# Windowed attention computed in sets of 256 or 512 queries in an encoder block on eight cores

## The diff under test

Mixer B's attention works in sets: 256 queries for dilations 1 and 4 (three score matmuls of 128, 128 and 256 columns side by side in one bank), eight residues of 64 queries, 512 in all, for dilation 16 (eight score matmuls in one bank). Each set has one exponential and one mask product of 512 columns, in the four 512-column buffers that mixer A uses, in place of eight buffers of 256. The value product of a 256-query set is three matmuls and its sums are two of 256 columns; a 512-query set has eight value matmuls in one output bank, one sum matmul of 512 columns in the other, and one addition from each. The constants in `cbf` grow from 832 to 1344 columns.

```diff
-        maskB = cbf[:, 384:640]
-        mask0 = cbf[:, 640:768]
-        mask2 = cbf[:, 768:832]
+        maskF = cbf[:, 256:768]
+        maskM = cbf[:, 768:1280]
+        mask2 = cbf[:, 1280:1344]
 
...
-        pbufsB = [ab(10752 + 128 * i, 10752 + 128 * (i + 1)) for i in range(8)]
...
-        def steps(n):
-            hs, g = iters[n]
-            out = []
-            idx = 0
-            for qq in range(4):
-                if g == 2:
-                    for rr in range(4):
-                        r = 4 * qq + rr
-                        out.append(("S", idx, r * 128, r * 64, 64, mask2))
-                        out.append(("C", qq, rr * 64, 64, [(r, idx, 0)], [idx]))
-                        idx += 1
-                else:
-                    kb, qb, jf, vb = (0, 0, 2 * qq, 0) if g == 0 else (qq * 384, qq * 256, 0, qq * 3)
-                    first = (qq == 0) if g == 0 else True
-                    prev = None
-                    for j in range(jf, jf + 3):
-                        if j == jf:
-                            out.append(("S", idx, kb + 128 * j, qb + 128 * j, 128, mask0 if first else maskB[:, 128:256]))
-                            up = 0
-                        elif j == jf + 2:
-                            out.append(("S", idx, kb + 128 * j, qb + 128 * (j - 1), 128, maskB[:, 0:128]))
-                        else:
-                            out.append(("S", idx, kb + 128 * j, qb + 128 * (j - 1), 256, maskB))
-                        if prev is not None:
-                            out.append(("C", qq, (j - 1 - jf) * 128, 128, [(vb + j - 1, prev[0], prev[1]), (vb + j, idx, 0)],
-                                        [prev[0]] + ([idx] if j == jf + 2 else [])))
-                        prev = (idx, up if j == jf else 128)
-                        idx += 1
-                out.append(("X", qq))
-            return out
-
...
-                for st in steps(n):
-                    if st[0] != "S":
-                        continue
-                    idx, kcol, qcol, n_, mask = st[1:]
+                kq = [("kT", n % 2), ("qT", n % 2)]
+                for qq in range(2 if g == 2 else 4):
                     b = yield from X.alloc("S")
-                    p = yield from X.alloc("pbB")
-                    MM(pb[b][:, 0:n_], kT[:, kcol:kcol + 128], qT[:, qcol:qcol + n_], True, True,
-                       [("kT", n % 2), ("qT", n % 2)], [PS(b)])
-
-                    def ex(b=b, p=p, n_=n_, mask=mask, key=(n, idx)):
-                        ACT(pbufsB[p][:, 0:n_], pb[b][:, 0:n_], AF.Exp, [PS(b)], [("pbufB", p)], scale=SCALE)
+                    p = yield from X.alloc("pb")
+                    if g == 2:
+                        for r in range(8):
+                            MM(pb[b][:, 64 * r:64 * r + 64], kT[:, (8 * qq + r) * 128:(8 * qq + r + 1) * 128],
+                               qT[:, (8 * qq + r) * 64:(8 * qq + r + 1) * 64], True, True, kq, [PS(b)], inc=(r == 7))
+                    else:
+                        kb = 256 * qq if g == 0 else 384 * qq
+                        qb = 256 * qq
+                        MM(pb[b][:, 0:128], kT[:, kb:kb + 128], qT[:, qb:qb + 128], True, True, kq, [PS(b)], inc=False)
+                        MM(pb[b][:, 128:256], kT[:, kb + 256:kb + 384], qT[:, qb + 128:qb + 256], True, True, kq, [PS(b)], inc=False)
+                        MM(pb[b][:, 256:512], kT[:, kb + 128:kb + 256], qT[:, qb:qb + 256], True, True, kq, [PS(b)])
+
+                    def ex(b=b, p=p, g=g, qq=qq, key=(n, qq)):
+                        ACT(pbufs[p], pb[b][:], AF.Exp, [PS(b)], [("pbuf", p)], scale=SCALE)
                         X.free("S", b)
                         yield
-                        TT(pbufsB[p][:, 0:n_], pbufsB[p][:, 0:n_], mask, ALU.mult, [("pbufB", p), "cbf"], [("pbufB", p)])
+                        if g == 2:
+                            pv = pbufs[p].rearrange("p (r i) -> p r i", r=8)
+                            TT(pv, pv, mask2.unsqueeze(1).to_broadcast([128, 8, 64]), ALU.mult, [("pbuf", p), "cbf"], [("pbuf", p)])
+                        else:
+                            TT(pbufs[p], pbufs[p], maskF if (g == 1 or qq == 0) else maskM, ALU.mult, [("pbuf", p), "cbf"], [("pbuf", p)])
                         X.setf(("PB",) + key, p + 1)
                         yield
...
-                sts = [s_ for s_ in steps(n) if s_[0] != "S"]
-                ob = None
-                for st in sts:
-                    if st[0] == "C":
-                        qq, ocol, n_, parts, fin = st[1:]
-                        if ob is None:
-                            ob = yield from X.alloc("O")
-                        for (vch, idx, pc) in parts:
-                            yield from ge(("PB", n, idx), 1)
-                        bufs = [X.get(("PB", n, idx)) - 1 for (vch, idx, pc) in parts]
-                        for j, (vch, idx, pc) in enumerate(parts):
-                            MM(pb[ob][:, ocol:ocol + n_], vtok[:, vch * 128:(vch + 1) * 128], pbufsB[bufs[j]][:, pc:pc + n_],
-                               (j == 0), (j == len(parts) - 1), [vkey, ("pbufB", bufs[j])], [PS(ob)])
-                        for j, (vch, idx, pc) in enumerate(parts):
-                            MM(pb[ob][:, 256 + ocol:256 + ocol + n_], ones_bf, pbufsB[bufs[j]][:, pc:pc + n_],
-                               (j == 0), (j == len(parts) - 1), ["cbf", ("pbufB", bufs[j])], [PS(ob)])
-                        for idx in fin:
-                            X.free("pbB", X.get(("PB", n, idx)) - 1)
-                        X.later(partial(at_add, 1.0 / (16 if g == 2 else 8)))
-                        yield
+                for qq in range(2 if g == 2 else 4):
+                    ob = yield from X.alloc("O")
+                    yield from ge(("PB", n, qq), 1)
+                    p = X.get(("PB", n, qq)) - 1
+                    pk = ("pbuf", p)
+                    P_ = pbufs[p]
+                    if g == 2:
+                        for r in range(8):
+                            MM(pb[ob][:, 64 * r:64 * r + 64], vtok[:, (8 * qq + r) * 128:(8 * qq + r + 1) * 128],
+                               P_[:, 64 * r:64 * r + 64], True, True, [vkey, pk], [PS(ob)], inc=(r == 7))
+                        X.later(partial(at_add, 0.25))
+                        yield
+                        lb = yield from X.alloc("O")
+                        MM(pb[lb][:], ones_bf, P_, True, True, ["cbf", pk], [PS(lb)])
+                        X.free("pb", p)
+                        X.later(partial(at_add, 0.25))
+                        yield
+                        for a, bk in ((0, ob), (1, lb)):
+                            av = UL.rearrange("p a (i r) -> p a r i", r=16)[:, a, 8 * qq:8 * qq + 8, :]
+                            TT(av, pb[bk][:].rearrange("p (r i) -> p r i", r=8), av, ALU.add, [PS(bk), "UL"], ["UL"])
+                            X.free("O", bk)
+                            yield
+                        continue
+                    vc = 2 * qq if g == 0 else 3 * qq
+                    MM(pb[ob][:, 0:256], vtok[:, (vc + 1) * 128:(vc + 2) * 128], P_[:, 256:512], True, False, [vkey, pk], [PS(ob)], inc=False)
+                    MM(pb[ob][:, 0:128], vtok[:, vc * 128:(vc + 1) * 128], P_[:, 0:128], False, False, [vkey, pk], [PS(ob)], inc=False)
+                    MM(pb[ob][:, 128:256], vtok[:, (vc + 2) * 128:(vc + 3) * 128], P_[:, 128:256], False, True, [vkey, pk], [PS(ob)], inc=False)
+                    MM(pb[ob][:, 256:512], ones_bf, P_[:, 256:512], True, False, ["cbf", pk], [PS(ob)], inc=False)
+                    MM(pb[ob][:, 256:512], ones_bf, P_[:, 0:256], False, True, ["cbf", pk], [PS(ob)])
+                    X.free("pb", p)
+                    X.later(partial(at_add, 0.25))
+                    yield
+                    src = pb[ob][:].rearrange("p (a n) -> p a n", a=2)
+                    if g == 0:
+                        yield from ge("epB", hs)
+                        CP(UL[:, :, qq * 256:(qq + 1) * 256], src, [PS(ob)], ["UL"])
                     else:
-                        qq = st[1]
-                        src = pb[ob][:].rearrange("p (a n) -> p a n", a=2)
-                        if g == 0:
-                            yield from ge("epB", hs)
-                            CP(UL[:, :, qq * 256:(qq + 1) * 256], src, [PS(ob)], ["UL"])
-                        elif g == 1:
-                            av = UL.rearrange("p a (i r) -> p a r i", r=4)[:, :, qq, :]
-                            TT(av, src, av, ALU.add, [PS(ob), "UL"], ["UL"])
-                        else:
-                            av = UL.rearrange("p a (i r) -> p a r i", r=16)[:, :, 4 * qq:4 * qq + 4, :]
-                            TT(av, src.rearrange("p a (r i) -> p a r i", r=4), av, ALU.add, [PS(ob), "UL"], ["UL"])
-                        X.free("O", ob)
-                        ob = None
-                        yield
```

(55 more changed lines are left out.)

## The program it belongs to

```python
def dilated_band_attention(q, k, v, dilation, half):
    # q/k/v (B,S,H,D); key offsets k*dilation, |k| <= half, padded keys masked
    ...
    s = jnp.einsum('brnqhe,brnkhe->brnhqk', qb, kband).astype(jnp.float32) * scale
    s = jnp.where(valid[None, None, :, None], s, -1e30)
    m = jnp.max(s, axis=-1, keepdims=True)
    p = jnp.exp(s - m)
    l = jnp.sum(p, axis=-1)
    o = jnp.einsum('brnhqk,brnkhe->brnqhe', p.astype(v.dtype), vband)
    o = o / l.transpose(0, 1, 2, 4, 3)[..., None].astype(o.dtype)
    lse = (m[..., 0] + jnp.log(l)).transpose(0, 1, 2, 4, 3)
...
def reference(...):
    h = rms_norm(x, norm_gain[l])
    proj = jnp.einsum('bsd,dc->bsc', h, w_in[l])        # 11776 columns
    # mixer A: 8 query heads, 2 key/value heads, dense attention, gate
    ya = grid_gqa_attention(qa, ka, va) * jax.nn.silu(ga)
    pa = jnp.einsum('bsc,cd->bsd', ya, w_branch_a[l])
    # mixer B: (window, dilation) = (128, 1), (512, 4), (2048, 16), 4 heads each
    for g, (window, dilation) in enumerate(B_PATTERNS):
        o_g, lse_g = dilated_band_attention(qb[:, :, g], kb[:, :, g], vb[:, :, g],
                                            dilation, window // (2 * dilation))
    wts = jax.nn.softmax(jnp.stack(lses, axis=0), axis=0)
    ob = jnp.sum(wts[..., None].astype(x.dtype) * jnp.stack(outs, axis=0), axis=0)
    yb = ob.reshape(B, S, B_WIDTH) * jax.nn.silu(gb)
    pb = jnp.einsum('bsc,cd->bsd', yb, w_branch_b[l])
    merged = (jax.nn.sigmoid(za + merge_gate_bias[l, 0]) * pa
              + jax.nn.sigmoid(zb + merge_gate_bias[l, 1]) * pb)
    x = x + jnp.einsum('bsd,de->bse', merged, w_out[l])
    return rms_norm(x, final_norm_gain)
```

## Baseline

| quantity | value |
|---|---|
| time, median of 3 runs | 1264.55 us (1264.3 to 1266.21) |
| profiled execution | 1261.92 us |
| its span on the slowest core | 1260.1 us (all cores: 1255.9 to 1260.1) |
| TensorE busy | 1189.2 us (94%) |
| ScalarE busy | 529.0 us (42%) |
| VectorE busy | 504.4 us (40%) |
| GpSimd busy | 79.3 us (6%) |
| share of the chain that ended last | PE 88%, DMA 5%, DVE 3%, ACT 2%, issue 2% |
| DMA | 102.06 MB, mean 81 GB/s |
| chain of waits, 500 to 870 us | PE 92.2%, ACT 3.3%, issue 2.2%, DVE 2.1% |
| ScalarE PSUM to bf16, mean of one, 520 to 900 us | 128 columns 282 ns, 256 columns 380 ns, 512 columns 597 ns |
| VectorE mask product, mean of one, 520 to 900 us | 64 columns 189 ns, 128 columns 219 ns, 256 columns 291 ns |
| VectorE addition from PSUM into UL, mean of one, 520 to 900 us | 946 ns |
| TensorE, 128 columns, a row of eight | 0.61 us; one alone 0.22 us |

### Profiler output for the unedited kernel

One profiled execution on the slowest core, in us unless ns is written; L12 is line 12 of the kernel. 1 busy time (PEld: TensorE's weight loads), 2 busy tenths in 40 slices (PEclk: granted clock), 3 DMA queues, 4 the chain that ended last, 5 costly groups with the idle time before them and its releaser, 6 DMA issues.

```text
span 1260.1 us, 18061 instructions; the slowest of 8 cores (1255.9 to 1260.1 us)
## 1 busy us (share of the span) xinstructions
PE 1189.2 (94%) x6156; PEld 568.7 (45%) x6156; DVE 504.4 (40%) x848; ACT 529.0 (42%) x1019; POOL 79.3 (6%) x165
## 2 busy tenths in 40 slices
PE   3777999999999999999999999989999999999997
PEld 0324644444444455454445445444444444444443
DVE  0458433333332254556565365542212212212245
ACT  3445377777778543444554354331111111111232
POOL 1000100000000000000000000001111111110000
PEclk9887999999999999999999999999999999999999
DMA  9855262022122222322332331015656644529624
GB/s 227 248 160 140 41 94 34 17 35 34 34 44 41 45 43 49 51 51 51 58 57 46 56 54 30 1 23 95 105 95 111 107 78 79 89 47 245 156 100 167
DMA packets 27176, 102.06 MB, mean 81 GB/s; under 512 B 3408, under 2 KB 5584, under 8 KB 23504
## 3 DMA queue, kind: packets, MB, share of 16 engines
q0 software_dynamic: 20304, 63.14, 30.5%
q1 hardware_dynamic: 6784, 37.78, 8.9%
HBM read 155.64 MB, written 8.39 MB: 130 GB/s over the span
## 4 chain that ended last, share of the span: by engine, by line
PE 88%; DMA 5%; DVE 3%; ACT 2%; issue 2%; DVEq 0%; SPq 0%; ACTq 0%
PE pb L218 88%; DMA s_arena<-xt 2%; DMA s_gain<-xt 2%; DVE s_hT L218 1%; ACT s_arena L218 1%; DVE s_arena L218 1%; DMA s_yaT<-xt 1%; ACT s_wsl L218 0%; ACT s_rs L218 0%; SPq L218 0%; DVEq L1267 0%; ACTq L216 0%; DVEq L216 0%; DVE s_yaT L218 0%; ACT s_stat L218 0%
## 5 line engine op out<-in xcount | busy, mean ns | idle before, releaser
L218 PE MATMUL pb<-s_hT,s_wsl 128*128 128x512 bf16 (+1 forms) x3456 | 756.7, 372 | 5.9 <-DVE s_hT L218 3.2
L218 PEld LDWEIGHTS pb<-s_hT,s_wsl 128*128 128x128 bf16 x3456 | 326.4, 99 | 369.1 <-issue 21.2
L218 ACT ACTIVATE s_arena<-pb 128x512 bf16<-128x512 f32 (+8 forms) x720 | 341.6, 511 | 311.6 <-PE pb L218 253.4
L218 PE MATMUL pb<-s_arena 128*128 128x512 bf16 (+3 forms) x864 | 214.9, 312 | 12.2 <-ACT s_arena L218 6.6
L218 DVE TENSOR_TENSOR s_arena<-pb,s_arena 128x512 f32<-128x512 f32 x96 | 78.0, 813 | 259.4 <-PE pb L218 254.9
L218 ACT ACTIVATE s_arena<-pb,s_mb 128x512 f32<-128x512 f32 x64 | 43.6, 687 | 240.1 <-PE pb L218 240.1
L218 PE MATMUL pb<-s_arena,s_cbf 128*128 128x512 bf16 (+2 forms) x472 | 133.2, 311 | 0.9 <-ACT s_arena L218 0.9
L218 DVE TENSOR_TENSOR s_arena<-s_arena 64x512 bf16<-64x512 f32 (+2 forms) x144 | 111.5, 775 | 40.4 <-ACT s_arena L218 34.0
L218 PEld LDWEIGHTS pb<-s_arena 128*128 128x128 bf16 x864 | 82.1, 98 | 97.5 <-issue 18.9
L218 POOL DMA_DIRECT2D s_wsl<-w_in x92 | 48.6, 529 | 963.2 <-PE pb L218 946.1
L218 DVE TENSOR_TENSOR s_arena<-s_arena,s_rope 128x512 f32<-128x512 f32 (+3 forms) x136 | 89.8, 660 | 4.6 <-DVE s_arena L218 0.6
(11 more groups left out here) (55 smaller groups left out, 466.6 us busy)
## 6 DMA issues: line engine op xcount, KB each, us to landing
s_wsl<-w_in POOLq DMA_DIRECT2D x92, 512.0 KB, 5.6
y<-s_arena SPq DMA_DIRECT2D x16, 512.0 KB, 2.7
s_yaT<-xt SPq DMA_DIRECT2D x7, 1024.0 KB, 8.7
s_wsl<-wba POOLq DMA_DIRECT2D x16, 256.0 KB, 4.7
s_hT<-xr SPq DMA_DIRECT2D x4, 1024.0 KB, 16.9
s_hT<-wout POOLq DMA_DIRECT2D x8, 512.0 KB, 34.2
s_ybT<-xt SPq DMA_DIRECT2D x3, 1024.0 KB, 13.4
s_gain<-xt SPq DMA_DIRECT2D x3, 1024.0 KB, 16.7
```

The costliest lines, as they stand in the source:

```text
L218: ins = getattr(engine, fn[0])(**fn[1])
```

## Expected

The prediction took TensorE to bound the kernel where the change acts: 1264.5 us, minus 9 us of shortened waits, plus 1 us for the constants' load, gave 1256.5 us, range 1243 to 1267.

## Measured

Faster: a run takes 1.5% less time than it did.

The kernel after takes 1244.85 us (1244.41 to 1246.01) against 1264.42 us of the kernel before beside it: a ratio of 0.9847, 95% interval 0.983 to 0.9864, 19.6 us faster. The profiled execution has a span of 1244.4 us on the slowest core.

A forecast was written before the change was run, and what follows sets the result against it.

The forecast's parts named there:

- TensorE bounds mixer B, and the columns stay the same: From 720 to 800 us TensorE is busy 76.98 of 80 us; same columns streamed, dropping 152 instructions gives nearly nothing.
- Less ScalarE and VectorE work is not on the path by itself: Exponentials: ScalarE 20.6 us less; mask products: VectorE 12 us less; neither sum on the path by itself.
- The stalls sit behind the chain of exponential and mask, and one exponential for three or eight shortens it: In bursts without projections TensorE goes step by step behind exponential and mask; one exponential for three or eight shortens each chain.
- no projection left to issue: The bursts on the path, where TensorE has only attention and goes step by step behind exponential and mask.
- Of 29 us off TensorE in the chain of waits a third is saved, 9 us: Chain of waits from 500 to 870 us: matmuls hold 92.2%, about 29 us do not; 9 us taken as saved.
- The constants' load may cost 1 us at the start: At the start, bound by input transfers, the constants' load grows by 62% and may cost 1 us.
- The strongest way to the other side, sets that hold the output banks, exposes 0.2 us for each of 40 sets: Sets hold both output banks until VectorE additions and change issue order: some 0.2 us each, 1270 us; chance of slower 0.18.

## Review

### Why the direction was right and the size wrong

The main cause of the 19.6 us: in the kernel before TensorE ran out of projections several times in each head slot, because the two PSUM banks that they may use both held tiles that waited for ScalarE and VectorE. What it had left then was attention in single tiles, each behind its own bank, exponential and mask, and it stood still between them. That the stop of the projections is the necessary part is shown by the kernel before with a third bank for projections as its only edit (the issue order is made anew with it): 1243.1 us beside 1264.6, all of the gain without one set. With the third bank in both, the unchanged and the changed attention took 1243.1 and 1244.6 us. That sets do away with these stalls in another way is shown by mixer B's stretch, 480.5 us before, 461.0 us after and 460.0 us with the third bank alone.

An estimate from the traces says how far the two ways are the same. The stretch streams 442.7 us of columns at 2.4 GHz in all three kernels, and a matmul costs some 2.6 ns above its columns (one of 512 starts every 216 ns). What is left over are stalls: 29.8 us before, 11.5 us with the sets, 10.1 us with the third bank alone. The fixed issue order, built again from each kernel's source, tells at which bursts of attention matmuls the projections had no bank, 41 of 156 before. Of the stalls 19.4 us lay in and right behind such bursts before, 6.6 us with the sets and none with the third bank; elsewhere it was 10.4, 4.9 and 10.1 us. So the third bank takes away these stalls alone, and the sets take two thirds of them and half of the others. A part of the stalls is TensorE's clock. In the kernel before, a stretch of 3.4 us with less than 1 us of columns was followed by matmuls of 256 columns that started every 0.21 us, at 1.2 GHz in place of 2.4; by the granted clock the lower level cost mixer B's stretch 5.1 us before, 1.7 us with the sets and 3.4 us with the third bank.

Point by point:

- **TensorE bounds mixer B, and the columns stay the same.** Right. From 500 to 860 us TensorE's groups are busy for nearly the whole time in both kernels, and 152 matmuls fewer brought nothing by themselves: single tiles with the third bank open were as fast as sets. Matmuls of 64 columns follow each other every 0.03 us, which is 64 columns at 2.4 GHz and 3 ns. The Trainium skill, page "TensorE: Matmul & The Clock Gate", section "Back-to-back issue gap", puts the issue floor for up to 64 columns at about 25 ns; the trace agrees, as its 0.03 us lie above that floor.
- **Less ScalarE and VectorE work is not on the path by itself.** Right, but the sums were off. I took 20.6 us less for ScalarE and 12 us for VectorE; the profiles show 11.2 and 9.9 (the mask products alone gave the 12: 29.2 us before, 16.9 us after). For ScalarE the mean of one was multiplied by the count, but operations in a row overlap: 63 exponentials of 64 columns with a mean of 224 ns were busy for 10.9 us together, 173 ns each.
- **The stalls sit behind the chain of exponential and mask, and one exponential for three or eight shortens it.** This step failed in its reason. With the sets kept and every exponential and mask product cut back to the old widths the kernel still took 1244.7 us, a ratio to before of 0.9856 against 0.9847, and with TensorE's order held besides 1246.2 us. The narrow operations are worth about 3 us. What TensorE missed was other work to issue meanwhile. The words "no projection left to issue" named the condition, and the prediction never asked what stopped the projections.
- **Of 29 us off TensorE in the chain of waits a third is saved, 9 us.** This is the term of the sum that was mis-sized: mixer B's stretch became 19.5 us shorter. The share of the chain was also the wrong measure. Its part off the matmuls fell from about 8% to 3.5% in the changed kernel, but in the kernel with the third bank alone, which is as fast, it is 9.6%:

```profile
by line: PE pb L218 90.4%; DVE s_arena L218 5.0%; issue 2.8%; ACT s_arena L218 1.6%; DVEq L216 0.1%; ACTq L216 0.1%
```

  The chain follows one thread of releases, and a piece on ScalarE or VectorE stands in it even where TensorE works on something else. A stretch's length against its columns is a better measure: mixer B's stands 37.8 us above its 442.7 us before, 18.3 us with the sets and 17.4 us with the third bank alone. It tells how much there is to gain, though not how much of it sets would take.
- **The constants' load may cost 1 us at the start.** Not contradicted, and not shown: the first projection weight load came 32.0 us after the start in place of 30.9 us, but it came at 31.7 us in the kernel before with the third bank, whose constants are those of before.
- **The strongest way to the other side, sets that hold the output banks, exposes 0.2 us for each of 40 sets.** It happens, at the eight dilation 16 sets: TensorE waits there 6.3 us on VectorE for a free output bank, 2.9 us ahead of value products and 3.4 us ahead of sums. The rest of its 8.2 us of waits on VectorE is one of 1.9 us at mixer B's end, which the kernel before has too, at 2.3 us. So the price came near the reckoned one, 0.2 us for 40 sets or 8 us (1272.5 us, where I wrote 1270), and what the sets gained outweighed it.

What is not settled is which property of a set makes it enough. With only the score tiles in sets the kernel took 1250.5 us (ratio 0.9875), with only value products and sums in sets 1247.2 us (0.9856), and with one score bank in place of three 1242.5 us (0.9826), so neither the number of score tiles in flight nor either side alone is what is needed. All three have the sets' four buffers of 512 columns, which hold 12 or more tiles between exponential and value product, in place of eight buffers of one tile each; these were not run by themselves. All of these also move the issue order, and the order alone, with the instructions of before untouched, gave 2.6 us (0.9979). Giving single tiles half a bank each, which would have raised the tiles in flight and nothing else, was not tried; TensorE would then write a bank while ScalarE reads it, and no run here shows what comes of that.

### What to carry to other kernels

Where one bottleneck engine works through two interleaved streams, look at the times when one of them is absent, and find the resource that stops it, before making the other one coarser. Here one number, a bank kept in reserve, was worth as much as the rewritten attention, and both together no more than one. Compare a stretch's length with the columns that it streams: that shows stalls that hide in the tails of short matmuls, and neither explicit waits nor the shares of the chain do.

### What the runs showed of the hardware

- Short ScalarE operations in a row overlap. In the kernel before, from 520 to 900 us, the means and busy times were 224 ns and 10.9 us for 63 of 64 columns, and 282 ns and 12.4 us for 48 of 128. In the sets with narrow operations and TensorE's order held, eight exponentials stand directly behind each other, and 67 operations of 64 columns (64 of them exponentials) took 8.6 us together, 128 ns each, at a mean recorded length of 303 ns:

```profile
L218 ACT ACTIVATE s_arena<-pb 128x64 bf16<-128x64 f32 x67 | 8.6, 303 | 4.5 <-PE pb L218 4.1
```

  One that follows none lasts 223 ns in that run, and in the rows of eight they start 103 ns apart, so each saves 120 ns, while the recorded length grows along the row. The Trainium skill, page "ScalarE: Activation LUTs", section "What ACT_TABLE_LOAD costs", says that ACTIVATEs back to back overlap by about 93 ns. The overlap is larger here, and the measurement decides. A row of eight narrow exponentials takes about 8 x 128 ns = 1.03 us, against 597 ns of a wide one, and not 8 x 224 ns = 1.79 us.
- A mask product of 512 columns with the 64-column mask repeated, or with a full mask, took 425 ns on VectorE, near the 0.44 us that the rows of 128 and 256 columns gave.
- TensorE's clock fell after a stall of the kernel before: 15 short matmuls, less than 1 us of columns, stood in 3.4 us, and the next 16 matmuls of 256 columns took 3.55 us, one tail included, for 1.71 us of columns at 2.4 GHz. The granted clock from 750 to 765 us was 0.89.
